# Queries, attention gates and two merge gates: four-pass products replaced by three passes on split weights, and the second key's turning moved

## The diff under test

Nine products (`aq` 1 to 3, `az` 0 to 3, `gb` 0 and 1), which were plain float32 products on raw weights, become three-pass products; for them the core's own rows of x are split once more into the buffer that the split pairs no longer use. All pieces from the first attention values on (but the late ones) become PAIRED: their high parts stand two to a buffer of split pairs, their low parts are written over the raw weights, and a raw buffer is free only when its product is over. From the third key block on all low parts are put by VectorE instead of GpSimd, at fixed places in its order (`low_before`). The second key block of a pair is turned in the even head instead of at the end of the odd one. Besides, at the start nine instead of twelve filling matmuls run and the gate bias comes behind the first tile of x; at the end the sum of the squares is taken before the last product with `post`.

```diff
 PIECES = X_TILES + [piece for piece in LOADS if piece[0] != "xc"]
 LAST_USE = {piece: name for name in ORDER for piece in pieces_of(name)}
 
-SPLIT_PIECES = [piece for piece in LOADS if piece[0] not in UNSPLIT]
+LATE = [("gb", n, p) for n in (2, 3) for p in range(2)] + [("wo", n, p) for n in range(4) for p in range(2)]
+PAIRED = [piece for piece in LOADS[LOADS.index(("av", 0, 0)):] if piece not in LATE]
+SPLIT_PIECES = [piece for piece in LOADS if piece[0] not in UNSPLIT or piece in PAIRED]
 BY_VECTOR = [piece for piece in SPLIT_PIECES
              if piece[0] in ("mq", "mv", "xc") or piece in (("mk", 0, 0), ("mk", 1, 0), ("ak", 0, 0), ("wa", PAIRS - 1, 1))]
+HEADS = SPLIT_PIECES[SPLIT_PIECES.index(("ak", 2, 0)):]
+BY_VECTOR = [piece for piece in SPLIT_PIECES if piece in BY_VECTOR or piece in HEADS]
 BY_GPSIMD = [piece for piece in SPLIT_PIECES if piece not in BY_VECTOR]
 MORE_SPLIT = 2
...
+        if SPLIT_PIECES[i] in PAIRED:
+            out.append((None, None))
+            continue
         if SPLIT_PIECES[i] in IN_X_PLACE:
             slot = SPLIT + MORE_SPLIT + IN_X_PLACE.index(SPLIT_PIECES[i])
...
 RAW_BUFFERS = raw_buffers()
 
 
+def high_place(piece):
+
+    buffer = RAW_BUFFERS[LOADS.index(piece)][0]
+    return (1, 2, 0)[buffer // 2], buffer % 2
+
+
 
 
...
+        low_scope = ExitStack()
+        low_raw = [sb(f"w_low{i}", [P, PIECE], F32R, at=low_scope) for i in range(RAW)]
+        low_scope.close()
         raw = [sb(f"w_raw{i}", [P, PIECE]) for i in range(RAW)]
         wsp = [sb(f"w_split{i}", [P, 2, PIECE], F32R) for i in range(SPLIT)]
...
 
+        own_parts = wsp[SPLIT - 1][:].rearrange("p x (k s) -> p x k s", k=KT)
+
+        def tile_of(piece, part):
+
+            if piece not in PAIRED:
+                return parts_of(piece)[:, part]
+            if part == 1:
+                return low_raw[RAW_BUFFERS[LOADS.index(piece)][0]][:]
+            slot, half = high_place(piece)
+            return wsp[slot][:, half]
+
         def parts_of(piece):
             return (wsp + more_split + first_split)[SPLIT_BUFFERS[SPLIT_PIECES.index(piece)][0]]
...
             if before is not None:
-                return LAST_USE[LOADS[before]] if LOADS[before] not in SPLIT_PIECES else None
+                return LAST_USE[LOADS[before]] if LOADS[before] not in SPLIT_PIECES or LOADS[before] in PAIRED else None
             if LOADS[i] in IN_KEYS_PLACE:
                 return ("tr", MH - 3)
...
             slot, last = SPLIT_BUFFERS[i]
-            if last is not None:
+            if SPLIT_PIECES[i] in PAIRED:
+                place = high_place(SPLIT_PIECES[i])[0]
+                users += [LAST_USE[SPLIT_PIECES[n]] for n in range(i) if SPLIT_BUFFERS[n][0] == place]
+            elif last is not None:
                 users.append(LAST_USE[SPLIT_PIECES[last]])
             elif slot in range(SPLIT, SPLIT + MORE_SPLIT):
...
                 begin(name)
-                from_own(name, lambda k: xo_f[:, k, LEFT:LEFT + P]).then_inc(ring_done, 1)
+                if pieces_of(name)[0] in PAIRED:
+                    pe.wait_ge(own_again_v, 1)
+                    mm = product(ring(name, 0, COLS), lambda a, k: own_parts[:, a, k], lambda b, k: row_tile(name, b, k), KT)
+                else:
+                    mm = from_own(name, lambda k: xo_f[:, k, LEFT:LEFT + P])
+                mm.then_inc(ring_done, 1)
 
             def keys(name, halves=(0, 1)):
...
                     pe.matmul(ps[:, 7, :], brow[:, 0:P], brow[:, 0:HALF], start=True, stop=True)
 
             pe.wait_ge(set_v.sem, set_v.after("zeros"))
-            keep_busy(12)
-            pe.wait_ge(bias_v, 1)
-            pe.matmul(ps[:, 5, 0:GATES], ones[:], gate_diag[:], start=True, stop=True).then_inc(bias_pe, 1)
+            keep_busy(9)
             pe.wait_ge(wg_v.sem, wg_v.after("lo"))
             for t in range(KT):
...
                         mm.then_inc(gates_pe.sem, 1)
+                if t == 0:
+                    pe.wait_ge(bias_v, 1)
+                    pe.matmul(ps[:, 5, 0:GATES], ones[:], gate_diag[:], start=True, stop=True).then_inc(bias_pe, 1)
                 if t % 2 == 1:
                     j = t // 2
...
+
+            turn_low = [0]
+
+            def low_before(name):
+
+                while turn_low[0] < len(HEADS):
+                    piece = HEADS[turn_low[0]]
+                    user = before_in_buffer(SPLIT_PIECES.index(piece))
+                    if user is not None and ORDER.index(user) >= ORDER.index(name):
+                        return
+                    dve.wait_ge(w_high, SPLIT_PIECES.index(piece) + 1)
+                    low(tile_of(piece, 1), load_of(piece)[0][:], tile_of(piece, 0)).then_inc(w_low_vector, 1)
+                    turn_low[0] += 1
 
             def cells(t):
...
 
-            dve.wait_ge(x_loaded[0], 16)
-            dve.tensor_tensor(squares[0], xraw[:, 0], xraw[:, 0], ALU.mult).then_inc(squared_v, 1)
             for k in range(KT):
                 x_low(k)
+                if k == 0:
+                    dve.tensor_tensor(squares[0], xraw[:, 0], xraw[:, 0], ALU.mult).then_inc(squared_v, 1)
                 if k % 2 == 1:
                     j = k // 2
...
             branch_copy(3)
+            dve.wait_ge(own_again_a, 1)
+            low(own_parts[:, 1], xo_f[:, :, LEFT:LEFT + P], own_parts[:, 0]).then_inc(own_again_v, 1)
             dve.wait_ge(anorm_loaded, 16)
 
...
                 j = h // 2
                 softmax(h)
                 if h % 2 == 0:
-                    if h == 0:
-                        ka_turn(1)
-                    ka_low(h + 1)
+                    ka_turn(h + 1)
                     a_values_low(h)
                     if j > 0:
                         output_low(j - 1)
                     pt_low(h)
+                    ka_low(h + 1)
+                    low_before(("av", h))
                     if h == 0:
                         dve.wait_ge(ga_a.sem, ga_a.after("sig"))
...
                     else:
                         branch_add(j - 1)
+                    low_before(("wa", j - 1) if j > 0 else ("az", 0))
                     gated(h)
                 elif h < AH - 1:
+                    low_before(("ak", h + 1))
                     ka_copy(h + 1)
                     pt_low(h)
                     a_query(j + 1)
@@ -1585,15 +1640,15 @@
                     ka_copy(h + 2)
                     a_gate(j + 1)
                     a_query_low(j + 1)
+                    low_before(("ak", h + 2))
                     a_gate_scaled(j + 1)
-                    ka_turn(h + 2)
                     gated(h)
                     a_gate_product(j + 1)
                 else:
                     merge_bias(1)
                     pt_low(h)
                     merge_bias(2)
-                    low_part(("wa", j))
+                    low_before(("gb", 1))
                     gated(h)
                     add_gated(2, slice(0, 3 * COLS), False)
...
                 cols = slice(c * COLS, (c + 1) * COLS)
                 dve.wait_ge(tail_a.sem, tail_a.after(f"c{c}"))
+                if c == 3:
+                    dve.tensor_reduce(tst[:, 4:5], tst[:, 0:4], AX_X, ALU.add).then_inc(tail_v.sem, 1)
                 dve.tensor_tensor(of[:, cols], ring(("wo", c), 0, COLS), post[:, cols], ALU.mult).then_inc(tail_v.sem, 1)
-            dve.tensor_reduce(tst[:, 4:5], tst[:, 0:4], AX_X, ALU.add).then_inc(tail_v.sem, 1)
             dve.wait_ge(tail_a.sem, tail_a.after("rstd"))
             dve.wait_ge(tail_v.sem, tail_v.after("c3"))
...
             ka_high(0)
             split_before(("ak", 1))
             gather(1)
+            act.wait_ge(*over(("ak", 1)))
+            high(own_parts[:, 0], xo_f[:, :, LEFT:LEFT + P]).then_inc(own_again_a, 1)
             split_before(("wm", 3))
 
             def output_high(j):
@@ -1948,13 +2006,12 @@
                 j = h // 2
                 if h % 2 == 0:
                     softmax_exp(h)
-                    if h == 0:
-                        give_back(1)
-                    ka_high(h + 1)
+                    give_back(h + 1)
                     a_values_high(h)
                     if j > 0:
                         output_high(j - 1)
                     pt_high(h)
+                    ka_high(h + 1)
                     if h == 0:
                         act.wait_ge(gs_v.sem, gs_v.after("clamp"))
...
-                    split_before(("aq", j + 1))
+                    split_before(("ak", h + 1))
                     pt_high(h)
                     gather(h + 1)
                     give_back(h + 1)
                     ka_high(h + 1)
-                    split_before(("az", j + 1))
+                    split_before(("ak", h + 2))
                     gather(h + 2)
-                    split_before(("qt", j + 1))
                     a_query_high(j + 1)
                     a_gate(j + 1)
-                    give_back(h + 2)
                     head_rstd(h)
                 else:
```

(22 more changed lines are left out.)

## The program it belongs to

```python
def _layer(x, ...):
    xn = _rmsnorm(x, pre_g)
    proj = xn @ w_in          # 1024 x (m_qk | m_v | m_g | m_o | m_z | a_q | a_k | a_v | a_z | g_merge)
    ...                       # h_a: four mLSTM heads, gated by m_o and m_z
    # attention: 8 heads, two 64-wide queries and keys each, values of 128
    aq, ak = rope(a_q), rope(a_k)          # the first 16 of 64 dimensions are turned
    p = softmax(aq @ ak.T * 64 ** -0.5)    # two maps for each head
    o = (p[0] - lam * p[1]) @ av
    h_b = rmsnorm(o, a_norm_g) * (1 - lam_init) * silu(a_z)
    g_a, g_b = split(sigmoid(g_merge + b_merge), 2)
    y = g_a * (h_a @ w_branch_m) + g_b * (h_b @ w_branch_a)
    return x + _rmsnorm(y @ w_out, post_g)
```

## The kernel as it stood

| | |
|---|---|
| three executions | 515.43, 517.47 and 541.74 us, median 517.47 us |
| profiled execution, its own time | 521.01 us |
| its span on the slowest core (core 1) | 519.3 us |
| spans of cores 0 to 7 | 512.0, 519.3, 514.5, 509.6, 513.3, 509.7, 512.0, 508.3 us |
| granted TensorE clock, cores 0 to 7 | 0.993 to 0.999 |
| busy on core 1: TensorE matmuls | 496.5 us (96%), 2770 instructions |
| VectorE, ScalarE, GpSimd | 273.0 us (53%), 198.1 us (38%), 61.0 us (12%) |

### Profiler output for the unedited kernel

How to read it: one execution, slowest core, us unless ns; L and a number is a source line. 1 busy time by engine, 2 the same in 40 slices (tenths; PEclk the granted TensorE clock), 3 DMA queues, 4 the chain that set the end, 5 groups by cost and what they waited for, 6 DMA issues and landing times.

```text
span 519.3 us, 6857 instructions; the slowest of 8 cores (508.3 to 519.3 us)
## 1 busy us (share of the span) xinstructions
PE 496.5 (96%) x2770; PEld 424.3 (82%) x2770; DVE 273.0 (53%) x479; ACT 198.1 (38%) x328; POOL 61.0 (12%) x31
## 2 busy tenths in 40 slices
PE   6999999999899999999999998899999999999985
PEld 3378888888788888788998877888899888998864
DVE  5787898978744442433434344434264442644632
ACT  4872254435554432213434043241342413424421
POOL 0000020100000000105102050032310323101000
PEclk9999999999999999999999999899999999999999
DMA  8974042729895517288003544010370113706901
GB/s 217 336 240 122 0 132 72 202 67 256 242 267 182 162 42 207 69 235 271 11 1 122 135 126 146 1 40 18 135 255 1 42 24 128 254 1 215 355 39 40
DMA packets 27439, 70.23 MB, mean 135 GB/s; under 512 B 2960, under 2 KB 11920, under 8 KB 27408
## 3 DMA queue, kind: packets, MB, share of 16 engines
q1 hardware_dynamic: 21504, 65.76, 40.5%
q10 hardware_dynamic: 5904, 4.04, 3.2%
HBM read 67.17 MB, written 0.52 MB: 130 GB/s over the span
## 4 chain that ended last, share of the span: by engine, by line
PE 84%; DMA 5%; DVE 5%; ACT 3%; issue 2%; ACTq 1%; SPq 0%; DVEq 0%
PE ps L630 50%; PE ps L638 20%; PE ps L887 2%; PE ps L909 2%; DMA w_raw<-pieces 2%; DMA turn_in<-k_f 2%; DMA k_f<-turn_in 2%; PE ps L680 1%; PE ps L899 1%; PE ps L694 1%; PE ps L661 1%; PE ps L672 1%; PE ps L755 1%; PE ps L774 1%; PE ps L910 1%
## 5 line engine op out<-in xcount | busy, mean ns | idle before, releaser
L630 PE MATMUL ps<-x_split,w_split 128*128 128x512 f32 x576 | 134.7, 392 | 0.0
L630 PEld LDWEIGHTS ps<-x_split,w_split 128*128 128x128 f32 x576 | 107.6, 188 | 23.4 <-issue 1.1
L600 POOL TENSOR_TENSOR w_split<-w_raw,w_split 128x1024 fp32r<-128x1024 f32 x24 | 59.3, 2486 | 383.5 <-ACT w_split L1653 383.5
L630 PE MATMUL ps<-w_split,x_split 128*128 128x256 f32 x768 | 95.5, 286 | 0.9 <-DVE v_split L1455 0.9
L630 PEld LDWEIGHTS ps<-w_split,x_split 128*128 128x128 f32 x768 | 93.9, 194 | 2.6 <-issue 2.6
L638 PE MATMUL ps<-w_raw,x_own_f 128*128 128x256 f32 x352 | 78.8, 380 | 2.0 <-issue 1.9
L638 PEld LDWEIGHTS ps<-w_raw,x_own_f 128*128 128x128 f32 x352 | 66.1, 190 | 12.0 <-issue 3.0
L630 PE MATMUL ps<-pT_m,w_split 128*128 128x512 f32 x192 | 45.5, 396 | 0.0
L630 PEld LDWEIGHTS ps<-pT_m,w_split 128*128 128x128 f32 x192 | 35.9, 188 | 8.5
L1653 ACT ACTIVATE w_split<-w_raw 128x1024 fp32r<-128x1024 f32 x32 | 32.6, 1049 | 24.5 <-DMA w_raw<-pieces 22.5
L1455 DVE SCALAR_TENSOR_TENSOR v_split<-ps,rstd_columns,v_split 128x256 fp32r<-128x256 f32 x32 | 13.8, 477 | 36.1 <-ACT v_split L1653 36.1
(11 more groups left out here) (252 smaller groups left out, 629.5 us busy)
## 6 DMA issues: line engine op xcount, KB each, us to landing
w_raw<-pieces SPq DMA_DIRECT2D x90, 512.0 KB, 7.1
late_raw<-pieces SPq DMA_DIRECT2D x12, 512.0 KB, 13.0
x_tiles<-xT SPq DMA_DIRECT2D x8, 512.0 KB, 10.4
branch_raw<-pieces SPq DMA_DIRECT2D x8, 512.0 KB, 6.7
turn_in<-k_f ACTq DMA_DIRECT2D x16, 64.0 KB, 2.1
k_f<-turn_in ACTq DMA_DIRECT2D x16, 64.0 KB, 4.6
x_own_raw<-xoT SPq DMA_DIRECT2D x1, 528.0 KB, 15.5
order_mask<-consts SPq DMA_DIRECT2D x1, 512.0 KB, 18.0
```

The lines of the kernel that those rows point to most:

```text
L600: pool.tensor_tensor(parts_of(piece)[:, 1], load_of(piece)[0][:], parts_of(piece)[:, 0].bitcast(F32), ALU.subtract).then_inc(w_low_pool, 1)
L630: mm = pe.matmul(dst, st(a, k), mv(b, k), start=(start and k == 0 and n == 0), stop=(stop and k == count - 1 and n == len(PASSES) - 1))
```

## Expected

TensorE was taken to bound the kernel where the change acts; 517.5 us less 5.0 for the nine products, less 2.0 for the turning, plus 0.5 for small new waits gave 511.0 us, range 506.5 to 515.5.

## Measured

The edit cost 5.0% of the run time.

| | before | changed |
|---|---|---|
| median | 517.16 us | 543.27 us |
| ratio, 95% interval | | 1.0495 [1.0459, 1.0531] |
| profiled execution, its own time | 521.01 us | 543.67 us |
| spans of cores 0 to 7, us | 508.3 to 519.3 | 541.9, 531.7, 536.7, 531.0, 540.0, 531.3, 536.8, 530.6 |
| granted TensorE clock | 0.993 to 0.999 | 0.972 to 0.983 |

The account below looks back on a forecast made before the run.

Parts of the forecast that it names:

- TensorE bounds the kernel, so shorter products shorten the end: From 330 us on TensorE is busy 181 of 189 us, so shortening its own products shortens the end.
- A three-pass product takes 2.9 us in place of 3.45, 5 us for nine: Main term, the nine products: 24 three-pass matmuls replace each float32 product, saving 0.55 us each, about 5.0 us.
- With the turning behind the softmax the wait for late gathered rows is gone, worth 2 us: Second term, head 2 on core 1: TensorE's 3.29 us wait for probabilities goes, put at 2 us.
- Most of VectorE's 43 us of new low parts are hidden, 0.5 us for small waits: Behind an odd head's softmax: about 35 low parts at 1.22 us, mostly hidden; 0.5 us allowed for new waits.
- raw buffers come free later, but six pieces ahead leaves 15 us for a load: Weight loads: raw buffers come free later, yet six pieces ahead still leaves some 15 us for a load.
- The strongest way to the other side: VectorE stands at a high part or load, 4 us in each of four pairs: 527 us; slower by over 2%: 0.06.

## Afterwards

### Why the prediction was wrong

**The main cause.** The change made the kernel 26 us slower (517.2 to 543.3 us, 1.0495) chiefly because it put three pieces of work in series ahead of the hand-over of the first head's values in heads 2, 4 and 6: three low parts of weights on VectorE ahead of the softmax (3.5 us), the turning of the second key with the give-back that ScalarE must issue (about 2.7 us), and three high parts of weights on ScalarE (2.95 us). TensorE then waited 4.2 to 4.7 us in each of the three heads, and its granted clock fell to half around each wait; in head 6 of the slowest core the product behind it took 14.1 us in place of 11.6. With the turning put back alone the kernel took 534.4 us, with the high parts behind the values 529.3 us, with the low parts on GpSimd 528.8 us, with turning and high parts both moved 528.3 us. The turning moved alone in the old kernel cost nothing (517.1 us). So none of the three is the cause by itself: with either the low parts or the high parts taken out, the waits that the other two left were 2.4 us at most. The stalls of these heads are worth 15 us together.

**The second cause** is head 7. The low parts are written over the raw weights, so a buffer comes free only when its product is over, and the weights of merge gate 1 are loaded only after the last values. Their splitting stands ahead of the last softmax, with little work of TensorE's to hide it: the stretch from the last scores to the last transpose of the probabilities went from 8.1 us to 13.8 us on the median core and 15.8 us on the slowest. With the two merge gates plain again, on top of the two moves, it was 8.1 us again and the kernel took 524.0 us. With only the load of the merge bias issued earlier, on top of the two moves, the kernel took 526.2 and 528.0 us: VectorE's wait for the bias was gone, but the first weights took 6.6 us from issue to high part where they had taken 5.2 us, at a DMA share near 1.

**What is left** of the difference is some 6 us at 524.0 us, although seven of the nine products are still shorter there, by some 4 us together. About 2 us of it lie in the end and go mostly with the buffers too: the weights of merge gate 2 are loaded later, and on six of the eight cores TensorE waited 0.6 to 2.4 us for them; on the two others the end took 36 us, as before the change. In the attention heads TensorE waited 3.7 to 6.8 us by core where it had waited 1.2 us on most cores before, and on four cores the clock fell once. No run took these small waits apart.

Step by step:

- *TensorE bounds the kernel, so shorter products shorten the end.* It was busy 499.3 us of 541.9, and idle where it had not been. The step failed: it held only while nothing else reached TensorE's pace.
- *A three-pass product takes 2.9 us in place of 3.45, 5 us for nine.* Right in size for one product; the saving was there and was more than eaten up by waits. One gate product ran from 303.55 to the next work at 306.42 us, 2.87 us:

```profile
303.55 0.28 PE L662 MATMUL ps<-w_split 128*128 128x256 f32 x1
...
306.42 0.38 PE L866 MATMUL ps<-ident,q_pair 128*128 128x128 f32 x2
```

  The Trainium skill (FP8 and Floating Point Precision, TensorE Precision Notes) tells true float32 as four passes through the array; 3.45 to 2.87 us for four passes against three fits that, less than in proportion.
- *With the turning behind the softmax the wait for late gathered rows is gone, worth 2 us.* The wait of the softmax on the DMA is gone, but by itself this brought 0.9976 [0.9949, 1.0003], too little to be told from nothing; and the forecast did not follow the turning to its new place, between the softmax and the values.
- *Most of VectorE's 43 us of new low parts are hidden, 0.5 us for small waits; raw buffers come free later, but six pieces ahead leaves 15 us for a load.* This is the step that failed most: 0.5 us stood where some 31 us were lost (26 us slower, and the 5 us of the shorter products). The load was reckoned as a share (two thirds of the time busy) and not placed: three of the low parts, put behind the softmax of the odd head, ran just ahead of the next even head's softmax, on the one chain without room. The high parts that the same pieces cost ScalarE were not in the sum at all. And the room for loads was reckoned from a middle pair of heads; in head 7 the last pieces follow the values at once.
- *The strongest way to the other side: VectorE stands at a high part or a load and delays each pair, 16 us more, 527 us.* Near in place, with the small chance of 0.06 and too small. In kind it fits head 7, where VectorE stood 4.48 us at the merge bias; in heads 2, 4 and 6 it did not stand but worked (before its 36 low parts it was idle 6.3 us in the whole kernel). ScalarE's share of the chain and the clock were not in it. The clock could have been read beforehand: core 1 of the kernel before waited 3.29 us in head 2 and a window behind it showed

```profile
325.00:330.00 5.00, 3.84 (x21) 3.63 (x22) 4.36 (x8) 2.12 (x5) 0.00 (x0) 0.69 0.00 0
```

  and its heads 0 to 6 took 232.8 us where the median core took 226.1, 6.7 us more, with 6.0 us of waits in this stretch in place of 1.2.

### What to carry to other kernels

Where one engine is 96% busy, work moved to the engines beside it is to be placed, not summed: write down for each hand-over how long before TensorE's need the last step ends, and add every moved piece that stands ahead of it in any engine's order. Here, with the turning alone moved, the values were handed over 0.8 us ahead of TensorE's need; the low parts and the high parts put about 3 us each on the same chain, and TensorE waited over 4 us. An in-place scheme that holds buffers longer is judged at the end of the kernel, where the last loads have least work before them.

### What the runs showed of the hardware

TensorE's clock can fall around short waits, and whether it does varies. In the changed kernel it fell at the waits of 4.2 to 4.5 us in all three heads of core 0. With the turning put back, it was 0.75 in the window behind a wait of 2.65 us in head 2 and stayed at 1.00 behind a wait of 2.46 us in head 6 of the same execution. With the high parts behind the values, waits of 1.3 us left it at 1.00 on core 6, while on core 1 it was 0.66 in the window from 325 us behind a wait of 1.86 us. With the two merge gates plain again, two waits of 1.0 and 0.9 us on core 1 (until 318.08 and 320.09 us) were followed by a window at 0.66:

```profile
320.00:325.00 5.00, 4.91 (x28) 4.94 (x29) 5.00 (x7) 3.07 (x4) 0.00 (x0) 0.66 0.00 0
```

A low part of 128x1024 took 1.22 us on VectorE (36 of them, 42.4 us) and 2.49 us on GpSimd (24, 59.3 us), and the slower engine gave the faster kernel here (528.8 against 543.3 us), since it was off the chain. In the crowded end a load of the merge bias (512 KB) took 10.5 us to land, issued at 489.22 us with the weights' loads at a DMA share near 1.
